# A bidirectional RWKV-7 recurrence in 64x64 tiles, one head on each half of the partitions, both directions in one pass, with the serial chain issued between the next pair's matmul rounds

## Chip, cores and metric

The kernel runs on one core of one Trainium2 chip. The metric is the device time of the whole kernel in microseconds, the median of several runs. The kernel computes two transformer blocks in one launch; the change touches one part of the first block.

## The reference, cut to the part that the change touches

The first block mixes its tokens with a recurrence that runs over S = 512 tokens forwards and backwards. There are 8 heads of width 64. Each head carries a 64x64 state.

```python
def wkv7_scan(r, w, k, v, kk, a, reverse):
    def step(state, inp):
        ...
        sa = jnp.einsum('bhvk,bhk->bhv', state, -kk_t)
        state = (state * w_t[:, :, None, :]
        ...
        out = jnp.einsum('bhvk,bhk->bhv', state, r_t)
        return state, out
```

The mixer adds up the outputs of the two directions, which have decays and rates of their own but share r, v and kk. Behind it come an output projection, a feed-forward layer that gathers rows from large tables, and a second block of attention and a convolution; none of that is changed.

## The kernel before

The sequence is cut into NCH = 8 chunks of C = 64 tokens. Within a chunk the recurrence is turned into matrix products (a chunkwise form in which a 64x64 triangular matrix is inverted by repeated squaring), which don't depend on other chunks. Between chunks a chain of 8 steps remains: state(n+1) = M2(n) state(n) + C2(n), and out(n) = M1(n) state(n) + C1(n). Everything is in full float32.

`recurrence` (L547) is called twice, once for each direction (L1240), and does `_chunks` and then `_chain`.

`_chunks` (L578) goes over PR = 4 pairs of heads. A pair's two heads lie in 128x128 block-diagonal matrices, so that one matmul of 128 rows by 128 columns does both, with half of its products being zero times zero. For a pair there are ROUNDS = 14 rounds of matmuls (L802 to L869), and each round is issued for two halves of four chunks (i = 0, 1). The two halves alternate: while TensorE (PE in the profile) works on one half's round, VectorE (DVE, L715 to L771) and ScalarE (ACT, L784 to L812) take the results of the other half's round out of PSUM, masked, added, subtracted or copied, into SBUF, where the round after next finds its operands. TensorE's wait ahead of each half's round is for the evictions of the same half's round before:

```python
                        if n >= 2:
                            pe.wait_ge(dve_round, signals(DVE_IDLE, n - 2))
                            pe.wait_ge(act_round, signals(ACT_IDLE, n - 2))
```

Rounds 6, 8 and 10 hold one matmul a chunk ("short rounds"), the other rounds two to four. Every matmul is one call `mm` (L829), transposes are calls of `pe.transpose` (L839, L843, L845, L867).

What feeds a pair: SyncE's queue brings `fed` (decay, beta, kappa). `sum_up` on VectorE scans the decay (L704) and subtracts (L707), `grow_up` on ScalarE takes three exponentials (L777 to L779), and `prepare` (L614 to L633) multiplies them into the E tiles and M1. `prepare` runs on VectorE for the first pair, ahead of everything, and on GpSimd (POOL) for the other three, during the pair before. Ahead of the first pair VectorE also clears the block-diagonal tiles (L710, L711).

`_chain` (L893) begins when the chunks of all pairs are through. A step has 4 matmuls with M2 (L900) and 4 with M1 (L906), one for each pair, and VectorE adds C2 (L919) and C1 (L924); the next step needs the state that L919 writes. In the reverse direction C1 first takes up the forward direction's output (L915).

`chip.ident` is a 128x128 identity, `chip.stack2` two 64x64 identities on top of each other. `chip.ps` is PSUM, 8 banks of 128 partitions by 512 floats.

The functions that the diff touches are these, with the line numbers that the profile uses:

Of the kernel before, what the change touches and what calls it, by code (L numbers as in the profile page):

```python
# [546 lines left out]
def recurrence(nc, chip, b, A, rev):  # L547

    with ExitStack() as ctx:
        sb = lambda name, shape: ctx.enter_context(buffer(nc, name, shape, F32))
        M1 = sb("M1", [P, PR, NCH, P])
        M2 = sb("M2", [P, PR, NCH, P])
        C1 = sb("C1", [P, NCH, PR, HS])  # L560
        C2 = sb("C2", [P, NCH, PR, HS])
        with ExitStack() as inner:
            _chunks(nc, chip, b, A, rev, M1, M2, C1, C2, lambda n, s: inner.enter_context(buffer(nc, n, s, F32)))
        _chain(nc, chip, b, rev, M1, M2, C1, C2, sb)


ROUNDS = 14
DVE_IDLE = (8, 10)
ACT_IDLE = (6, 11, 12, 13)
# [8 lines left out]
def _chunks(nc, chip, b, A, rev, M1, M2, C1, C2, sb):  # L578
    E = {n: sb("E" + n, [P, NCH, P]) for n in ("alpha", "beta", "kappa", "beta_end", "kappa_end", "v")}
    cum = sb("cum", [P, S])  # L580
    grow = sb("grow", [P, 3, S])
    start = sb("chunk_start", [P, S])
    strict = sb("strict", [P, P])
    incl = sb("incl", [P, P])
    near = sb("near", [P, 2, P])
    far = sb("far", [P, 2, P])
    pend = sb("chunk_decay", [P, 2, NCH])
    blk = M2[:, 0, 0, :]
    fed = sb("fed", [P, 2, 3, S])
    B = []  # L590
    for i in range(2):
# [3 lines left out]
        w = B[-1]  # L595
        whole = w["DD"][:].rearrange("p u f -> p (u f)")
        w["Dn"] = whole[:, 0:4 * P].rearrange("p (u f) -> p u f", u=4)
        w["Dm"] = whole[:, 4 * P:8 * P].rearrange("p (u f) -> p u f", u=4)
        w["WA"] = whole[:, 0:4 * (HS + P)].rearrange("p (u f) -> p u f", u=4)
        w["RT"] = w["BT"]  # L600
    ps = chip.ps
    with stage(nc, "mask_step", "start_ready", "masks_ready", "summed", "grown", "prepared", "pe_round",
               "dve_round", "act_round", "v_step", "fed0", "fed1") as \
            (mask_step, start_ready, masks_ready, summed, grown, prepared, pe_round, dve_round, act_round,
             v_step, fed0, fed1):
        ends = 0 if rev else C - 1
# [4 lines left out]
        def wait_fed(eng, g):  # L611
            eng.wait_ge((fed0, fed1)[g % 2], 16 * (g // 2 + 1))

        def prepare(eng, done, g):  # L614


            eng.wait_ge(grown, 3 * g + 3)
# [9 lines left out]
            done.wait()  # L627
            done(eng.tensor_copy(pend[:, g % 2, :], grow[:, 0, ends:S:C]))
            done.wait()
            end = pend[:, g % 2, :].rearrange("p (c o) -> p c o", o=1).to_broadcast([P, NCH, P])  # L630
            eng.tensor_tensor(E["beta_end"][:], E["beta"][:], end, ALU.mult).then_inc(prepared, 1)
            eng.tensor_tensor(E["kappa_end"][:], E["kappa"][:], end, ALU.mult).then_inc(prepared, 1)

        def bc(m):
            return m.rearrange("p (o f) -> p o f", o=1).to_broadcast([P, 4, P])

        def banks(i, k, w=P):
            if w == P:
                return ps[:, 4 * i + k, :].rearrange("p (u f) -> p u f", u=4)
            return ps[:, 4 * i + k:4 * i + k + 2, :].rearrange("p b (u f) -> p (b u) f", u=2)  # L640

        def quad(i, k, u, w):
            if w == P:
                return ps[:, 4 * i + k, u * P:(u + 1) * P]
            return ps[:, 4 * i + k + u // 2, (u % 2) * 2 * P:(u % 2) * 2 * P + w]

        with nc.Block() as block:
            @block.gpsimd
            def _(pool):
                done = Steps(pool, mask_step)  # L650
# [2082 lines left out]
```

## Time and profile before

| what | value |
|---|---|
| time, median of 3 runs | 4214.49 us (4205.32 to 4226.21) |
| profiled execution, its span | 4219.5 us |
| TensorE busy over the span | 2899.0 us (69%) |
| VectorE busy | 2273.1 us (54%) |
| ScalarE busy | 934.2 us (22%) |
| GpSimd busy | 1497.4 us (35%) |
| the recurrence, both directions | 556.70 us of the span |

The profiled execution is a run of its own. Its span lies 5.0 us above the median of the three timed runs and inside their range, so the two can be compared as they stand. The recurrence is about an eighth of the kernel. In the profile MATMUL and LDWEIGHTS (PE and PEld) are counted apart: a float32 matmul is two passes, so one call shows as two MATMUL records and two LDWEIGHTS records, and a transpose as one of each.

### The profile page before, as it was taken

The numbers are of one execution on the slowest core, as the hardware profiler recorded it, in microseconds if no ns is written. First come the engines' busy times: TensorE is split into PE (matmuls) and PEld (weight loads), VectorE is DVE, ScalarE is ACT, GpSimd is POOL, SyncE is SP. The second block draws the span as 40 slices with busy tenths as digits, with TensorE's granted clock in tenths as the row PEclk, the third lists the DMA queues.
The fourth block names the chain that finished last, engine by engine and source line by source line (L and its number), as shares of the span: only waits on it lengthen the run. The fifth ranks groups of instructions, "written<-read, shape, count | busy, mean of one in ns | idle before, by whom it ended". The sixth has DMA issues, their size and how long they took to land. (4 is left out here: it accounts for less than half of the span.)

```text
span 4219.5 us, 39309 instructions
## 1 busy us (share of the span) xinstructions
PE 2899.0 (69%) x12736; PEld 2132.4 (51%) x12736; DVE 2273.1 (54%) x4460; ACT 934.2 (22%) x1606; POOL 1497.4 (35%) x1454
## 2 busy tenths in 40 slices
PE   7689799782049206900970198797799979857998
PEld 6389799671023102300330034655687877546876
DVE  4655554457766776677667623254455322365543
ACT  3322122130012001100210022242333222344332
POOL 0322021036887888788778873000000000000000
PEclk9899799786579658955995599886899989568999
DMA  3200000126899989989998896200222312002222
GB/s 118 104 16 1 23 9 1 60 95 210 299 329 364 327 311 353 359 311 323 363 359 310 317 369 228 78 1 26 88 96 83 91 65 62 30 25 95 99 75 89
DMA packets 188256, 692.29 MB, mean 164 GB/s; under 512 B 21168, under 2 KB 21424, under 8 KB 182256
## 3 DMA queue, kind: packets, MB, share of 16 engines
q0 software_dynamic: 147456, 536.94, 35.1%
q1 hardware_dynamic: 40688, 153.85, 10.7%
q8 instruction: 71, 1.16, 0.1%
q14 instruction: 41, 0.34, 0.0%
HBM read 681.24 MB, written 9.47 MB: 164 GB/s over the span
## 5 line engine op out<-in xcount | busy, mean ns | idle before, releaser
L1701 PE MATMUL ps<-row_ring,diag 128*128 128x512 f32 x1536 | 693.8, 605 | 900.5 <-ACT diag L1660 871.1
L1701 PEld LDWEIGHTS ps<-row_ring,diag 128*128 128x128 f32 x1536 | 284.2, 192 | 1310.5 <-ACT diag L1660 906.0
L1536 DVE CUSTOM_DVE_ANT_0 row_ring<-row_ring,h 128x1024 f32<-128x1024 f32 x512 | 627.3, 1227 | 221.1 <-DMA row_ring<-in_peer_u_dram,idx_now 211.2
L1515 POOL DMA_INDIRECT row_ring<-in_peer_u_dram,idx_now x512 | 625.5, 1222 | 146.0 <-issue 136.9
L1202 POOL TENSOR_TENSOR x_res<-x_res,post_normed 128x1024 f32<-128x1024 f32 x8 | 18.6, 2346 | 1612.6 <-DVE post_normed L1189 1612.6
L1515 POOL DMA_INDIRECT row_ring<-in_peer_v_dram,idx_now x512 | 526.5, 1028 | 145.7 <-issue 135.6
L1547 DVE SCALAR_TENSOR_TENSOR x_res<-row_ring,coef,x_res 128x1024 f32<-128x1024 f32 x128 | 164.7, 1287 | 327.5 <-DMA row_ring<-in_peer_v_dram,idx_now 327.5
L164 PE MATMUL ps<-h_parts,up_parts 128*128 128x512 f32 x704 | 276.1, 392 | 15.3 <-DVE up_parts L176 15.3
L165 PE MATMUL ps<-h_parts,up_parts 128*128 128x512 f32 x704 | 275.4, 391 | 0.0
L166 PE MATMUL ps<-h_parts,up_parts 128*128 128x512 f32 x704 | 275.3, 391 | 0.0
L1660 ACT ACTIVATE diag<-ident,coef 128x128 f32<-128x128 f32 x384 | 149.4, 400 | 501.9 <-PE ps L1701 496.3
L176 DVE TENSOR_TENSOR stream_w_parts<-row_ring,stream_w_parts 128x1024 fp32r<-128x1024 f32 (+1 forms) x80 | 96.8, 1212 | 296.6 <-ACT stream_w_parts L171 296.6
L164 PE MATMUL ps<-stream_w_parts,stream_x_parts 128*128 128x512 f32 x512 | 204.8, 400 | 27.3 <-DVE stream_x_parts L176 27.3
L164 PE MATMUL ps<-h_parts,w_parts 128*128 128x512 f32 x496 | 197.7, 399 | 24.5 <-DVE w_parts L176 16.7
L176 DVE TENSOR_TENSOR up_parts<-up_ring,up_parts 128x2048 fp32r<-128x2048 f32 x44 | 100.7, 2292 | 205.8 <-ACT up_parts L171 205.8
L165 PE MATMUL ps<-stream_w_parts,stream_x_parts 128*128 128x512 f32 x512 | 203.6, 398 | 0.0
L166 PE MATMUL ps<-stream_w_parts,stream_x_parts 128*128 128x512 f32 x512 | 202.9, 396 | 0.0
L165 PE MATMUL ps<-h_parts,w_parts 128*128 128x512 f32 x496 | 196.4, 396 | 0.0
L166 PE MATMUL ps<-h_parts,w_parts 128*128 128x512 f32 x496 | 196.1, 395 | 0.0
L1652 ACT ACTIVATE coef<-dots 128x128 f32<-128x128 f32 x4 | 1.2, 310 | 861.2 <-DVE dots L1539 861.2
L164 PEld LDWEIGHTS ps<-h_parts,up_parts 128*128 128x128 f32 x704 | 133.2, 189 | 43.2 <-DVE up_parts L176 15.8
L171 ACT ACTIVATE stream_w_parts<-row_ring 128x1024 fp32r<-128x1024 f32 (+1 forms) x80 | 83.6, 1047 | 316.6 <-PE ps L166 303.2
(468 smaller groups left out, 5758.4 us busy)
## 6 DMA issues: line engine op xcount, KB each, us to landing
up_ring<-in_ffn_w_up_dram SPq DMA_DIRECT2D x44, 1024.0 KB, 4.8
row_ring<-in_ffn_w_down_dram SPq DMA_DIRECT2D x44, 512.0 KB, 3.5
w_ring<-in_w_in_dram SPq DMA_DIRECT2D x20, 512.0 KB, 3.5
w_ring<-in_peer_wq_dram SPq DMA_DIRECT2D x16, 512.0 KB, 3.5
row_ring<-in_peer_u_dram,idx_now POOLq DMA_INDIRECT x512, 6.0
row_ring<-in_peer_v_dram,idx_now POOLq DMA_INDIRECT x512, 6.2
w_ring<-in_od_w_qk_dram SPq DMA_DIRECT2D x16, 512.0 KB, 3.6
fed<-rwkv_scratch SPq DMA_DIRECT2D x8, 768.0 KB, 4.9
```

Of the source, the lines that this page charges most:

```text
L164: pe.matmul(out, a[0], b[0], start=start, stop=False, skip_group_check=skip)
L165: pe.matmul(out, a[0], b[1], start=False, stop=False, skip_group_check=skip)
L166: return pe.matmul(out, a[1], b[0], start=False, stop=stop, skip_group_check=skip)
L171: return act.activation(parts[0], src, ACT.Copy)
L176: return dve.tensor_tensor(parts[1], src, parts[0].bitcast(F32), ALU.subtract)
L1202: pool.tensor_tensor(chip.x[:, t, :], chip.x[:, t, :], y[:, t, :], ALU.add).then_inc(added, 1)
L1515: pool.indirect_dma_start(ring[:, s, :], None, A["peer_u"] if kind == "u" else A["peer_v"], bass.IndirectOffsetOnAxis(ap=now[:, s:s + 1], ...
L1536: dve.tensor_tensor_reduce(ring[:, s, :], ring[:, s, :], h2[:, t, :], 1.0, 0.0, ALU.mult, ALU.add, dots[:, s:s + 1]).then_inc(u_used, 1)
L1547: dve.scalar_tensor_tensor(out=chip.x[:, t, :], in0=ring[:, s, :], scalar=coef[:, t, bass.ds(i * RING + s, 1)], in1=chip.x[:, t, :], op0=A ...
L1652: act.activation(coef[:, t, :], dot[:, t, :], ACT.Gelu).then_inc(gelu_done, 1)
L1660: act.activation(diag[:, s, :], chip.ident[:], ACT.Copy, scale=coef[:, t, bass.ds(i * RING + s, 1)]).then_inc(diag_ready, 1)
L1701: last = pe.matmul(chip.ps[:, bank + b2, :], diag[:, s, :], ring[:, s, b2 * 512:(b2 + 1) * 512], start=False, stop=False, skip_group_check ...
```

## The change

There is one call of `recurrence` for both directions, and `_chunks` and `_chain` are gone into it.

- **Tiles.** Everything is [128 partitions, 8 chunks, 64 columns]: head h of a pair lies on partitions 64h to 64h+63, and no tile is block-diagonal. `mm` now issues two matmuls of 64 rows by 64 columns, one for each head, on the upper and the lower half of the partitions; both write the same PSUM bank, each on its own half of the partitions. The four transposes are now matmuls with a 64x64 identity, in full float32. Rounds 11 and 12 have 128 moving columns, all others 64.
- **Directions in lockstep.** The two halves of a round (i = 0, 1) are now the two directions of the same pair, with all 8 chunks each, in place of four chunks each of one direction. There are 4 pairs in all in place of 4 in each direction. The two directions' contributions to the output are summed in one PSUM bank (`out_bank`).
- **Chain.** The chain of a pair is 7 steps for both directions together (the first state is zero, so step 1 reads C2 itself). The chains of the first three pairs are issued behind rounds 1 to 7 of the pair that follows; the last pair's stands alone at the end. Its adds are `step_on` on VectorE; its outputs add up in `out_bank`, which is copied to `b.out` once for each pair.
- **Feeding.** `prepare` works on whole tiles (6 multiplies and one small copy) with no clearing of tiles ahead; it runs on VectorE for pair 0, direction 0, and on GpSimd for the seven others. GpSimd also multiplies the decays into a diagonal tile PI, which VectorE waits for in round 12. M1 has three buffers, so that a pair's chain can still read it.
- **Evictions.** They are as many for a pair of heads as before, one for each i and operand, and move as many elements, but each covers 8 chunks of both heads of one direction, where it covered 4 chunks with their zero blocks. So a pair's two directions need one set of them in place of two.

How the instructions move. First TensorE at the end of a pair, rounds 10 to 13; before, x8 is two halves of four chunks, with both heads in one matmul (`ps` is PSUM, the other names are the operand tiles of the code; `DD` is the tile whose first part is WA):

```order
L829 MATMUL ps<-Fn_5,BT_5 128x128 x8
L829 MATMUL ps<-XA_5,R_5 128x192 x8
L829 MATMUL ps<-QB_5,DD_5 128x256 x8
L829 MATMUL ps<-V_5,Qv_5 128x64
L829 MATMUL ps<-DD_5,QB_5 128x64
L829 MATMUL ps<-V_5,kT_5 128x64
L829 MATMUL ps<-DD_5,QB_5 128x64
```

and the same place of the changed kernel, eight chunks and two directions:

```order
L827 MATMUL ps<-Fn_5,BT_5 64x64 x32
L827 MATMUL ps<-XA_5,R_5 64x128 x32
L827 MATMUL ps<-QB_5,WA_5 64x128 x32
L827 MATMUL ps<-V_5,Qv_5 64x64 x2
L827 MATMUL ps<-WA_5,QB_5 64x64 x2
L827 MATMUL ps<-V_5,kT_5 64x64 x2
L827 MATMUL ps<-WA_5,QB_5 64x64 x2
```

A call that was one instruction is two, for both heads, each with half the rows and half the columns; x32 is 2 directions of 8 chunks of 2 heads.

Next TensorE in the changed kernel in rounds 5 to 7 of the second pair, where the first pair's chain stands between the rounds:

```order
L827 MATMUL ps<-R_5,Dm_5 64x64 x2
L827 MATMUL ps<-states,M_5 64x64 x8
L827 MATMUL ps<-R_5,Dm_5 64x64 x32
L827 MATMUL ps<-states,M_5 64x64 x8
L827 MATMUL ps<-R_5,Fm_5 64x64 x2
L827 MATMUL ps<-Fm_5,R_5 64x64 x2
```

A step of the chain (`states,M`, 8 matmuls) now comes behind the second direction's round, ahead of the first direction's next one; before, these stood behind all pairs, as rows of `_chain`.

Last VectorE at the start of the second pair's rounds. Before:

```order
L727 TENSOR_TENSOR DD_5<-ps,near 128x512
L728 TENSOR_TENSOR Fn_5<-ps,far 128x512
L729 TENSOR_TENSOR DD_5<-ps,near 128x512
L730 TENSOR_TENSOR Fm_5<-ps,far 128x512
L732 TENSOR_TENSOR R_5<-ident,DD_5 128x512
L733 TENSOR_TENSOR QB_5<-ps,incl 128x4x128
```

and after:

```order
L740 TENSOR_TENSOR Dn_5<-ps,masks 128x512
L741 TENSOR_TENSOR Dm_5<-ps,masks 128x512
L742 TENSOR_TENSOR Fm_5<-ps,masks 128x512
L744 TENSOR_TENSOR QB_5<-ps,masks 128x8x64
L745 TENSOR_TENSOR R_5<-stack_0,Dn_5 128x512
L744 TENSOR_TENSOR QB_5<-ps,masks 128x8x64
L745 TENSOR_TENSOR R_5<-stack_0,Dn_5 128x512
L721 TENSOR_TENSOR states<-ps,C_5 128x128
L747 TENSOR_TENSOR BT_5<-ps,masks 128x512
```

The instructions cover 512 elements a partition as before, but all of them useful; one add of the chain (L721) has come in behind each of the rounds 1 to 6.

The diff, cut to its core:

```diff
+ROUNDS = 14
+DVE_IDLE = (8, 10, 13)
+ACT_IDLE = (6, 12)
+STEPS = NCH - 1
...
-        M1 = sb("M1", [P, PR, NCH, P])
-        M2 = sb("M2", [P, PR, NCH, P])
...
-        _chain(nc, chip, b, rev, M1, M2, C1, C2, sb)
...
-        B.append({n: sb(f"{n}{i}", [P, 4, w]) for n, w in (
-            ("DD", 2 * P), ("Fn", P), ("Fm", P), ("QB", 2 * P), ("BT", P), ("Qv", P), ("kT_", P),
-            ("V", HS), ("XA", HS + P), ("R", P))})
...
+        E = {n: sb("E" + n, [P, 2, NCH, C]) for n in ("alpha", "beta", "kappa", "beta_end", "kappa_end")}
+        M1 = sb("M1", [P, 3, 2, NCH, C])
...
+        B = [{n: sb(f"{n}{i}", [P, NCH, w * C]) for n, w in
+              (("Dn", 1), ("Dm", 1), ("Fn", 1), ("Fm", 1), ("R", 1), ("QB", 2), ("BT", 1), ("Qv", 1), ("kT_", 1),
+               ("V", 1), ("XA", 2), ("WA", 2))} for i in range(2)]
+        ps = chip.ps
+        out_bank, chain_bank = ps[:, 6, :].rearrange("p (u f) -> p u f", u=NCH), ps[:, 7, :]
...
-            bb, kd = fed[:, g % 2, 1, :], fed[:, g % 2, 2, :]
-            for dst, s_, w in ((E["alpha"][:], b.kk[:, g, :], 2), (E["beta"][:], bb, 1),
-                               (E["kappa"][:], kd, 1), (M1[:, g], b.rT[:, g, :], 0)):
-                for h in range(2):
-                    r = slice(h * HS, (h + 1) * HS)
-                    done(eng.tensor_tensor(dst[r, :, r], chunked(s_[r]), chunked(grow[r, w, :]), ALU.mult))
-            for h in range(2):
-                r = slice(h * HS, (h + 1) * HS)
-                done(eng.tensor_copy(E["v"][r, :, r], chunked(b.vT[r, g, :])))
...
+        def at(n, i):
+            return n if i == 0 else NCH - 1 - n
...
+            def prepare(eng, done, g, i):
...
+                done(eng.tensor_tensor(E["alpha"][:, i], chunked(b.kk[:, g, :]), chunked(grow[:, i, 2, :]), ALU.mult))
+                done(eng.tensor_tensor(E["beta"][:, i], chunked(bb), chunked(grow[:, i, 1, :]), ALU.mult))
+                done(eng.tensor_tensor(M1[:, g % 3, i], chunked(b.rT[:, g, :]), chunked(grow[:, i, 0, :]), ALU.mult))
+                done(eng.tensor_tensor(E["kappa"][:, i], chunked(kd), chunked(grow[:, i, 1, :]), ALU.mult))
+                end = pend[:, i, :].rearrange("p (c o) -> p c o", o=1).to_broadcast([P, NCH, C])
+                done(eng.tensor_tensor(E["beta_end"][:, i], E["beta"][:, i], end, ALU.mult))
+                eng.tensor_tensor(E["kappa_end"][:, i], E["kappa"][:, i], end, ALU.mult).then_inc(ready[i], 1)
...
+                            pool.wait_ge(ready[i], g + 1)
+                            if g:
+                                pool.wait_ge(dve_round, signals(DVE_IDLE, ((g - 1) * ROUNDS + 12) * 2 + i))
+                            end = pend[:, i, :].rearrange("p (c o) -> p c o", o=1).to_broadcast([P, NCH, C])
+                            pool.tensor_tensor(PI[:, i], bc(chip.stack2[:]), end, ALU.mult).then_inc(decay_ready, 1)
+                        pool.wait_ge(decay_ready, 2 * g + 2)
...
+                    def step_on(g, n):
+
+                        dve.wait_ge(chained, STEPS * g + n)
+                        if n < NCH - 1:
+                            state = chain_bank[:, 0:2 * HS].rearrange("p (i v) -> p i v", i=2)
+                            dve.tensor_tensor(st[:, n + 1], state, C2[:, n], ALU.add).then_inc(state_ready, 1)
+                        else:
+                            dve.tensor_copy(b.out[:, :, g, :], out_bank).then_inc(out_taken, 1)
...
+                                    rho = M1[:, g % 3, i]
+                                    done(dve.tensor_tensor(rho, rho, banks2(i)[:, :, 0:C], ALU.add))
+                                    dve.wait_ge(decay_ready, 2 * g + i + 1)
+                                    fin = dve.tensor_tensor(M2[:, i], banks2(i)[:, :, C:2 * C], PI[:, i], ALU.add)
+                                if r not in DVE_IDLE:
+                                    fin.then_inc(dve_round, 1)
+                            if g and 1 <= r < NCH:
+                                step_on(g - 1, r)
+                    for n in range(1, NCH):
+                        step_on(PR - 1, n)
...
-                                    last = mm(quad(i, 0, u, 256)[:, 0:HS + P], X("R"), X("XA"))
-                                elif r == 12:
-                                    last = mm(quad(i, 0, u, 256), w["WA"][:, u, HS:HS + P], X("QB"))
...
-                                    o1 = ps[:, 4 * i, u * HS:(u + 1) * HS]
-                                    mm(o1, X("Qv"), X("V"), stop=False)
-                                    mm(o1, w["QB"][:, u, 0:P], w["WA"][:, u, 0:HS], start=False)
-                                    o2 = ps[:, 4 * i + 1, u * HS:(u + 1) * HS]
-                                    mm(o2, X("kT_"), X("V"), stop=False)
-                                    last = mm(o2, w["QB"][:, u, P:2 * P], w["WA"][:, u, 0:HS], start=False)
-                            last.then_inc(pe_round, 1)
-
-
...
+                    def mm(dst, lhsT, rhs, **flags):
+                        for h in range(2):
+                            r = slice(h * HS, (h + 1) * HS)
+                            last = pe.matmul(dst[r], lhsT[r], rhs[r], **(flags or dict(start=True, stop=True)))
+                        return last
+
+                    def chain(g, n):
+
+                        if n > 1:
+                            pe.wait_ge(state_ready, (STEPS - 1) * g + n - 1)
+                        for i in range(2):
+                            c = at(n, i)
+                            now = C2[:, 0, i, :] if n == 1 else st[:, n, i, :]
+                            if n < NCH - 1:
+                                mm(chain_bank[:, i * HS:(i + 1) * HS], M2[:, i, c, :], now)
+                            last = mm(out_bank[:, c, :], M1[:, g % 3, i, c, :], now, start=False, stop=True,
+                                      skip_group_check=True)
+                        last.then_inc(chained, 1)
+
...
+                        for r in range(ROUNDS):
+                            for i in range(2):
+                                n = (g * ROUNDS + r) * 2 + i
+                                if r == 0:
+                                    pe.wait_ge(ready[i], g + 1)
+                                if n >= 2:
+                                    pe.wait_ge(dve_round, signals(DVE_IDLE, n - 2))
+                                    pe.wait_ge(act_round, signals(ACT_IDLE, n - 2))
...
+                                    X = lambda name, half=0: w[name][:, u, half * C:(half + 1) * C]
+                                    if r == 0:
+                                        mm(q(0), be, al)
+                                        mm(q(1), al, be)
+                                        last = mm(q(2), al, I)
...
+                                        last = mm(banks2(i)[:, u, :], X("R"), w["XA"][:, u, :])
+                                    elif r == 12:
+                                        last = mm(banks2(i)[:, u, :], X("WA", 1), w["QB"][:, u, :])
+                                    elif r == 13:
+                                        mm(out_bank[:, u, :], X("Qv"), X("V"), start=i == 0 and u == 0, stop=False,
+                                           skip_group_check=True)
+                                        mm(out_bank[:, u, :], X("QB"), X("WA"), start=False, stop=False,
+                                           skip_group_check=True)
+                                        to = bank(i, 0)[:, at(u, i), :]
+                                        mm(to, X("kT_"), X("V"), start=True, stop=False)
+                                        last = mm(to, X("QB", 1), X("WA"), start=False, stop=True)
+                                last.then_inc(pe_round, 1)
+                            if g and 1 <= r < NCH:
+                                chain(g - 1, r)
+                    pe.wait_ge(act_round, signals(ACT_IDLE, PR * ROUNDS * 2 - 1))
+                    for n in range(1, NCH):
+                        chain(PR - 1, n)
...
-        for rev in (False, True):
-            recurrence(nc, chip, b, A, rev)
+        recurrence(nc, chip, b, A)
```

## Rows read from the trace of the kernel before

**Rows 1.** the page: span, and busy time of each engine

```profile
span 4219.5 us, 39309 instructions
...
PE 2899.0 (69%) x12736; PEld 2132.4 (51%) x12736; DVE 2273.1 (54%) x4460; ACT 934.2 (22%) x1606; POOL 1497.4 (35%) x1454
```

**Rows 2.** stretches: length, PE, PEld, DVE, ACT, POOL busy (count), clock, DMA, GB/s

```profile
201.30:221.80 20.50, 0.00 (x0) 0.00 (x0) 17.02 (x22) 2.95 (x4) 7.02 (x16) 0.51 0.21 77
221.80:453.00 231.20, 217.62 (x1792) 209.56 (x1792) 120.77 (x215) 52.45 (x89) 46.02 (x39) 0.99 0.03 8
453.00:479.20 26.20, 25.01 (x120) 24.82 (x120) 6.58 (x16) 0.00 (x0) 0.00 (x0) 0.52 0.00 1
...
201.30:758.00 556.70, 485.65 (x3824) 469.02 (x3824) 290.70 (x505) 109.51 (x185) 106.06 (x110) 0.91 0.04 12
287.00:342.00 55.00, 51.95 (x433) 50.07 (x432) 28.70 (x52) 13.50 (x23) 15.34 (x13) 1.00 0.00 1
```

**Rows 3.** timeline of PE: start, duration, line, out<-in, rows*columns, shape, count

```profile
256.58 0.39 PE L829 MATMUL ps<-Fm,R 128*128 128x128 f32 x2
256.80 0.39 PE L829 MATMUL ps<-R,Fm 128*128 128x128 f32 x2
...
269.68 3.72 PE L829 MATMUL ps<-QB,DD 128*128 128x256 f32 x16
...
273.76 0.39 PE L829 MATMUL ps<-DD,QB 128*128 128x64 f32 x2
273.98 0.39 PE L829 MATMUL ps<-V,kT 128*128 128x64 f32 x2
```

**Rows 4.** timeline of PE: one head's logits, then two heads' logits

```profile
2828.79 0.79 PE L1817 MATMUL ps<-dkT,dqT 64*128 64x128 f32 x2
...
3737.57 0.80 PE L2348 MATMUL ps<-od_qk 64*128 64x128 f32 x4
```

**Rows 5.** clock in the stretches of those two

```profile
2827.00:2829.00 2.00, 2.00 (x8) 1.33 (x8) 0.78 (x4) 0.82 (x4) 0.00 (x0) 0.50 0.00 0
3737.50:3738.50 1.00, 0.87 (x5) 0.51 (x4) 0.96 (x3) 0.08 (x1) 0.00 (x0) 0.50 0.00 0
```

**Rows 6.** weight loads by form, 96 and 128 columns wide

```profile
L2041 PEld LDWEIGHTS ps<-cT,w_uq 128*96 128x96 f32 x32 | 5.2, 163 | 8.7 <-issue 7.6 <-ACT rope_turn L2060 1.1
...
L829 PEld LDWEIGHTS ps<-R,DD 128*128 128x128 f32 x192 | 26.9, 192 | 1.6 <-DVE XA L746 1.6
```

**Rows 7.** timeline of a short round: matmuls, then what waits

```profile
259.93 1.06 PE L829 MATMUL ps<-DD 128*128 128x128 f32 x8
...
260.74 0.68 DVE L751 TENSOR_TENSOR Fn<-ident,ps 128x512 f32<-128x512 f32 x1
...
261.47 1.16 PE L829 MATMUL ps<-DD 128*128 128x128 f32 x8 [0.48 <-DVE Fn L751]
```

**Rows 8.** VectorE, ScalarE, GpSimd by line, first direction

```profile
L742 DVE TENSOR_TENSOR R<-R,ps 128x512 f32<-128x512 f32 x16 | 11.0, 688 | 20.1 <-PE ps L829 19.7
...
L704 DVE TENSOR_TENSOR_SCAN cum<-chunk_start,fed 128x512 f32<-128x512 f32 x3 | 3.6, 1215 | 0.0
...
L790 ACT ACTIVATE DD<-ps 128x512 f32<-128x512 f32 x32 | 19.1, 597 | 57.0 <-PE ps L829 57.0
...
L623 POOL TENSOR_TENSOR Ebeta<-fed,grow 64x512 f32<-64x512 f32 x6 | 7.7, 1279 | 0.4
```

**Rows 9.** timeline of two steps of the chain, first direction

```profile
455.87 1.92 PE L900 MATMUL ps<-states,M 128*128 128x64 f32 x8
...
457.58 1.91 PE L906 MATMUL ps<-states,M 128*128 128x64 f32 x8
...
459.29 1.91 PE L900 MATMUL ps<-states,M 128*128 128x64 f32 x8
```

**Rows 10.** timeline of the recurrence's start

```profile
208.88 1.16 DVE L704 TENSOR_TENSOR_SCAN cum<-chunk_start,fed 128x512 f32<-128x512 f32 x1
...
212.57 1.41 DVE L623 TENSOR_TENSOR Ealpha<-kkT,grow 64x512 f32<-64x512 f32 x2 [1.80 <-ACT grow L779]
```

More of the change, by code:

```diff
@@ new lines, in recurrence, with bc, mask, bank @@
+def recurrence(nc, chip, b, A):
+    with ExitStack() as ctx:
+        sb = lambda name, shape: ctx.enter_context(buffer(nc, name, shape, F32))
+        fed = sb("fed", [P, 2, 3, S])
+        cum = sb("cum", [P, 2, S])
+        grow = sb("grow", [P, 2, 3, S])
+        start = sb("chunk_start", [P, 2, S])
+        pend = sb("chunk_decay", [P, 2, NCH])
+        E = {n: sb("E" + n, [P, 2, NCH, C]) for n in ("alpha", "beta", "kappa", "beta_end", "kappa_end")}
+        M1 = sb("M1", [P, 3, 2, NCH, C])
+        M2 = sb("M2", [P, 2, NCH, C])
+        PI = sb("decay_diag", [P, 2, NCH, C])
+        C2 = sb("C2", [P, NCH, 2, HS])
+        st = sb("states", [P, NCH, 2, HS])
+        masks = sb("masks", [P, 8, C])
+        wide = sb("wide_masks", [P, 3, P])
+        UP, LO, BLK, UP_INCL, LO_INCL, NEAR_UP, NEAR_LO, FAR = range(8)
+        far2 = sb("far_lower", [P, C])
+        B = [{n: sb(f"{n}{i}", [P, NCH, w * C]) for n, w in
[3 more added lines that the diff above has]
+        out_bank, chain_bank = ps[:, 6, :].rearrange("p (u f) -> p u f", u=NCH), ps[:, 7, :]
+        def bc(m):
+            return m.rearrange("p (o f) -> p o f", o=1).to_broadcast([P, NCH, C])
+        def mask(i, what):
+            if what == "strict":
+                return bc(masks[:, LO if i else UP, :])
+            if what == "incl":
+                return bc(masks[:, LO_INCL if i else UP_INCL, :])
+            if what == "near":
+                return bc(masks[:, NEAR_LO if i else NEAR_UP, :])
+            if what == "near_turned":
+                return bc(masks[:, NEAR_UP if i else NEAR_LO, :])
+            return bc(masks[:, FAR, :] if i else far2[:])
+        def bank(i, k):
+            return ps[:, 3 * i + k, :].rearrange("p (u f) -> p u f", u=NCH)
+        def banks2(i):
+            return ps[:, 3 * i:3 * i + 2, :].rearrange("p b (u f) -> p (b u) f", f=2 * C)
@@ L634, in bc @@
[L634 to L645, printed above, removed]
@@ L835, in _ @@
                                 if r == 0:
-                                    mm(quad(i, 0, u, 256)[:, 0:P], be, al)
-                                    mm(quad(i, 0, u, 256)[:, P:256], be, rh)
-                                    mm(q(2), al, be)
-                                    last = pe.transpose(q(3), al, chip.ident[:])
+                                    done(dve.tensor_tensor(w["Dn"][:], bank(i, 0), mask(i, "near"), ALU.mult))
+                                    done(dve.tensor_tensor(w["Dm"][:], bank(i, 1), mask(i, "near_turned"), ALU.mult))
@@ L840, in _ @@
+                                    fin = dve.tensor_tensor(w["Fm"][:], bank(i, 1), mask(i, "far_turned"), ALU.mult)
                                 elif r == 1:
-                                    mm(quad(i, 0, u, 256)[:, 0:P], ka, al)
-                                    mm(quad(i, 0, u, 256)[:, P:256], ka, rh)
-                                    last = pe.transpose(q(2), E["beta_end"][:, c, :], chip.ident[:])
+                                    done(dve.tensor_tensor(w["QB"][:, :, 0:C], bank(i, 0), mask(i, "incl"), ALU.mult))
```

459 lines of the change are left out of this document (184 added, 275 removed).

## The prediction

> **What bounds the kernel now.** I read the page's busy times first [rows 1]: TensorE is busy 69% of a span of 4219.5 us, an average over stages of different kinds, so it says little of this one. The windows come next [rows 2]. The recurrence runs from 201.3 to 758.0, 556.7 us, with TensorE busy 485.65, VectorE 290.70 and ScalarE 109.51. One direction is 20.50 us of set-up with TensorE at zero, 231.20 us of rounds with TensorE busy 94% at a granted clock of 0.99, and 26.20 us of chain at 0.52. In a piece of rounds (287 to 342, a pair of heads in one direction) TensorE is busy 51.95 of 55.00 us, VectorE 28.70, ScalarE 13.50, GpSimd 15.34. So TensorE sets the rounds, and what counts is how long a matmul keeps it.
>
> The timeline gives that pace [rows 3]. Records overlap, so I take the distance of starts: 256.58 to 256.80 is 0.22 us for one float32 matmul of 128x128 (two passes), 0.112 a pass. A matmul that moves only 64 columns but loads 128 also takes 0.22 (273.76 to 273.98), and one that moves 256 takes 3.72 / 16 = 0.2325 a pass. So a pass costs about the larger of its loaded and its moved columns, 0.112 for 128.
>
> The only stalls in the rounds are at short rounds [rows 7]: the second half's eight records last 1.06 us and the next ones wait 0.48 us for VectorE's L751, an eviction of 0.68. Per pair TensorE is idle 55.00 - 51.95 = 3.05 us [rows 2]. The chain's two rows of eight records take 1.91 us each at the low clock, 3.4 us from step to step (455.87 to 459.29) [rows 9].
>
> **The change, part by part.** I count in units of one `mm`: a float32 matmul of 64x64 for both heads, four MATMUL records. The rounds hold 3+3+3+2+3+3+1+2+1+2+1+1+1+4 = 30 `mm` a chunk, times 8 chunks, 2 directions, 4 pairs: 1920; rounds 11 and 12 move 128 columns, so their 128 count twice: 2048 units. The chain has 104 more, 78 between rounds and 26 at the end.
>
> *Price of a unit, the term that decides.* Two questions. Is a pass that loads 64 and moves 64 columns half as long as one of 128? Loads of fewer columns are shorter: 163 ns for 96, 192 for 128 [rows 6], and the pace follows the larger of the two widths [rows 3], so 0.056, an extrapolation, since nothing in this trace is 64 by 64. And do the two heads overlap? The nearest rows are two attention logits [rows 4]: one head on 64 partitions takes 0.79 us for two records, and two heads on the two halves of the partitions, four records, 0.80 us, at the same granted clock of 0.50 [rows 5]. That is two heads in the time of one, though they write different PSUM banks and here the heads write one bank, on different partitions. Both yes: a unit is 2 passes of 0.056 = 0.112 us. Both no: 4 passes of 0.112 = 0.448. Those are the ends; one yes gives 0.224. I take 0.112, because both nearest rows point there.
>
> A rule of the Trainium skill speaks against it. TensorEngine Tiling (Array Packing), section Restrictions and Gotchas, says that different row tiles cannot access the same PSUM bank at the same time; both heads here do. The rows above have two heads in two banks, so no run here shows it yet. By the rule the heads would run one behind the other, which is the second rival's time.
>
> *Rounds.* 2048 x 0.112 = 229.4 us, where 2 x 231.2 stood.
>
> *Chain between rounds.* 78 x 0.112 = 8.7 us on TensorE. Its adds on VectorE (128 elements) stand behind round r's evictions and ahead of round r+1's, and the state is needed a whole round later, so they lie under the matmuls. With that cover gone it would cost a wait of about a step each, 18 x 1 us.
>
> *Stalls.* A short round for one direction is 8 units x 0.112 = 0.90 us, as long as a half's was (8 passes of 0.112), and its eviction has 512 elements a partition as before, so the 3 us a pair recur; `sum_up` (scan 1215 ns [rows 8]) now stands twice in VectorE's order instead of once, ahead of rounds 3 and 5. 4 us a pair, 16 in all. Bounds: 0 and 30.
>
> *VectorE, ScalarE, GpSimd.* For a pair and both directions VectorE has the evictions of what was one direction, less the small diagonal products, plus a second `sum_up` and six adds: about 31 us of a pair's 61 (its evictions are 0.69 each [rows 8]). ScalarE gets parts of rounds 11, 13, 5 and three more exponentials: 13.5 becomes about 18. `prepare` on GpSimd is six multiplies of 512 elements at 1.28 us [rows 8], twice, with two products for PI: 18 us, between round 3 of a pair and the next pair's start some 47 us later. All are hidden. PI's second part waits until VectorE has round 12 done, but is needed a pair later. SyncE's loads wait for `prepare` and have most of a pair for them.
>
> *Start.* 20.50 us twice [rows 2]. The second goes. In the first the scan starts at 208.88, 7.6 us in, and `prepare` at 212.57, 3.7 us later, needing 9.2 us to 221.8 with its half-tile products [rows 10]. With clearing gone and seven whole-tile products at about 0.7, less at the front and 5 behind: about 15 us. The first matmuls run at half clock, about 3 us more. 18 in all; bounds 12 and 24.
>
> *Tail.* The chains of 26.2 and 27 us go. In their place stand 7 steps of 4 units at the low clock, 4 x 0.224 = 0.9 us, and a VectorE add with its hand-overs, 0.8: 12 us. Bounds 8 and 20.
>
> *Sum.* 229.4 + 8.7 + 16 + 18 + 12 = 284 us for 556.7: 273 less. Against the profiled 4219.5 this is 3947; the median of the runs is 5 us lower, so I say **3945**. Nothing behind the recurrence changes, and its output is ready at its end as before, so the gain passes on in full.
>
> **The rivals.** In general the time is 4219.5 - 556.7 + 2126 x (unit) + 36 to 46 us for stalls, start and tail; a hundredth of a us a unit is 21.3 us. Break-even is a unit of 0.245.
>
> *1. Partial overlap.* Each record costs something that doesn't shrink with columns, or loads get in each other's way: a unit of 0.15, 361 us for the recurrence, about 4020. For: there are 7680 records where 2 x 1792 stood [rows 2], in half the time, so four times as many per us. Against: [rows 4] show no loss. 0.12.
>
> *2. Heads one behind the other, or half the clock.* The shared bank, or a granted clock of 0.5 in the rounds, makes a unit 0.224: 476 + 36 = 512 us, 45 less than before, about 4172. For: the rows with two heads side by side have separate banks, and the clock is 0.50 where TensorE waits often [rows 2, 5]. Against: the rounds hold TensorE as busy as before, and those gave 0.99. 0.12.
>
> *3. Same or slower: a price for each record.* If a 64-wide pass costs as much as a 128-wide one, because what limits the pace is a cost for each load and matmul, and the heads don't overlap, a unit is 0.448 and the recurrence 988 us: 4650. In between, four records at 0.08 are 0.32: 4375. It decides from 0.061 a record on. For: that 64 moved columns cost as much as 128 in [rows 3] can be read as a fixed cost for each pass instead of the load's width. Against: the 0.80 us of four records beside 0.79 of two [rows 4]. No change at all is a narrow case of this, a unit between 0.235 and 0.255. Slower 0.13, same 0.05.
>
> The Trainium skill has a rule that lands there: TensorE: Matmul & The Clock Gate, section Step-by-step: what each phase is for, puts about 62 ns of microcode on each MATMUL when hardware decode is off. By it a unit is 4 x 0.062 = 0.248 (an estimate from that page), 563 us and about 4226, no change; whether it is off here no row shows, as records never follow each other faster than that in [rows 3].
>
> **How the numbers follow.** Forecast 0.58, partial overlap 0.12, serial heads or half clock 0.12, same 0.05, slower 0.13. The forecast's own range is 3905 (stalls, start and tail at their low ends, a little off the pace) to 3990 (a unit of 0.13). The range that holds 8 in 10 has to reach over both faster rivals: 3905 to 4190. All cases up to the second rival are faster by over 0.5% (21 us, about what measuring this kernel can tell from no change): 0.82 faster, 0.05 same, 0.13 slower.
>
> **What would show it.** The windows of the changed kernel: rounds of about 61 us a pair, clock near 1.0, VectorE near half busy. In the timeline of TensorE the starts of one unit's two heads nearly together and units 0.112 apart; 0.22 with one head behind the other is the second rival, 0.45 the third. Chain rows between rounds 1 and 7 with no wait for L721; a start of 15 to 18 us and a tail of about 12. The prediction is wrong above all if units don't come at 0.112, next if VectorE or ScalarE, with half the time for the work of a direction, is waited for in long rounds too.

## Result and the profile after

The changed kernel takes 3939.49 us (median of 4 runs, 3925.38 to 3942.29) beside 4219.58 for the kernel before on the same chip: a ratio of 0.9346 (95% interval 0.9312 to 0.9379). Its profiled execution has a span of 3940.3 us, 279.2 less than the 4219.5 of before [rows 1]. A second set of five runs gave 0.9344 (0.9318 to 0.9369). Page, changed kernel:

```profile
span 3940.3 us, 47276 instructions
...
PE 2667.3 (68%) x17008; PEld 1920.5 (49%) x17008; DVE 2106.8 (53%) x4150; ACT 903.5 (23%) x1558; POOL 1457.5 (37%) x1417
```

The same windows as in [rows 2]: start, rounds, last chain, the recurrence, and 200 us of rounds.

```profile
202.00:217.50 15.50, 0.00 (x0) 0.00 (x0) 9.77 (x11) 4.62 (x7) 10.64 (x20) 0.51 0.28 102
217.50:474.85 257.35, 252.58 (x7992) 251.37 (x7992) 112.02 (x177) 74.39 (x130) 59.60 (x54) 0.98 0.08 22
474.85:483.20 8.35, 4.53 (x104) 3.58 (x104) 2.44 (x7) 0.06 (x2) 0.01 (x1) 0.94 0.01 2
202.00:483.20 281.20, 257.11 (x8096) 254.95 (x8096) 124.23 (x195) 79.07 (x138) 70.25 (x74) 0.96 0.09 26
...
240.00:440.00 200.00, 196.66 (x6303) 195.87 (x6301) 90.09 (x143) 60.23 (x106) 53.25 (x48) 0.99 0.07 20
```

281.2 us stand where 556.7 stood: 275.5 of the 279.2 us come from the recurrence, and the other 3.7 are less than the runs of one kernel differ by. TensorE is busy 98% of the rounds at a clock of 0.98, VectorE 44%. TensorE's timeline in a long round is to be compared with [rows 3]; x4 is one unit, two passes for each head:

```profile
244.81 0.28 PE L827 MATMUL ps<-Dn,Dm 64*64 64x64 f32 x4
244.92 0.28 PE L827 MATMUL ps<-Dm,Dn 64*64 64x64 f32 x4
...
251.34 0.28 PE L827 MATMUL ps<-R,Dm 64*64 64x64 f32 x4
```

56 units lie between the first start and the last: 6.53 / 56 = 0.1166 us a unit. What TensorE waits for in the recurrence (total, times, longest):

```profile
PE ps L827 <- DVE Ekappa_end L637: 17.4, 1, 17.4
...
PE ps L827 <- issue: 2.6, 2, 2.0
...
PE ps L827 <- DVE states L721: 2.5, 6, 0.5
...
PE ps L827 <- DVE Fn L757: 1.1, 4, 0.4
```

The first is the start, L721 is waited for in the last chain only, and L757 is the short rounds' eviction. "issue" is a wait for nothing that the profile shows. The last chain's steps, 1.075 us apart:

```profile
476.13 0.68 PE L827 MATMUL ps<-states,M 64*64 64x64 f32 x16 [0.49 <-DVE states L721]
477.21 0.68 PE L827 MATMUL ps<-states,M 64*64 64x64 f32 x16 [0.39 <-DVE states L721]
```

### The profile page after: what moved, and what is told of

Same layout as the page of the kernel before. It is cut to its first block and busy times, and to the rows that moved or that the text cites. A ratio compares the mean times of both kernels' runs of the same rounds, so it can differ in the third digit from the quotient of the medians.

```text
span 3940.3 us, 47276 instructions
## 1 busy us (share of the span) xinstructions
PE 2667.3 (68%) x17008; PEld 1920.5 (49%) x17008; DVE 2106.8 (53%) x4150; ACT 903.5 (23%) x1558; POOL 1457.5 (37%) x1417
## 5 line engine op out<-in xcount | busy, mean ns | idle before, releaser
L1502 POOL DMA_INDIRECT row_ring<-in_peer_u_dram,idx_now x512 | 635.6, 1241 | 146.1 <-issue 137.0
L164 PEld LDWEIGHTS ps<-h_parts,up_parts 128*128 128x128 f32 x704 | 133.5, 190 | 43.0 <-DVE up_parts L176 15.1
```

Source lines behind the costliest of these rows:

```text
L164: pe.matmul(out, a[0], b[0], start=start, stop=False, skip_group_check=skip)
L1502: pool.indirect_dma_start(ring[:, s, :], None, A["peer_u"] if kind == "u" else A["peer_v"], bass.IndirectOffsetOnAxis(ap=now[:, s:s + 1], ...
```

## Experiments

A time given without an interval is one run; the changed kernel's own nine runs lie between 3921.21 and 3948.18 us, so differences of some 20 us between such times say nothing, and the traces decide there.

Two theories say why a unit costs 0.117 us. **W**: a pass costs the wider of its loaded and moved columns, and the two heads run side by side. **R**: nothing overlaps, a narrow record is simply short. Both fit the profile above.

**The price by itself.** A stage behind the recurrence with streams like these (`lo`, `hi` are partitions 0 to 63 and 64 to 127):

```diff
+                    for k in range(N):
+                        pe.matmul(at(k, 1, lo, HS), x(k, lo, HS), x(k, lo, HS), **go)
+                        pe.matmul(at(k, 1, hi, HS), x(k, hi, HS), x(k, hi, HS), **go)
```

> The changed kernel with a stage behind the recurrence that only measures TensorE: streams of 48 float32 matmuls each, on ones, into PSUM that nobody reads, at the high clock (160 full-size matmuls stand ahead of each half). Theory W (a pass costs the wider of its loaded and its moved columns, and the two heads overlap), in us a matmul of two passes: load 128 move 128: 0.224; load 128 move 64: 0.224; load 64 move 128: 0.224; load 64 move 64: 0.112; 64 rows, load 64 move 64: 0.112; load 32 move 32: 0.056. Two heads next to each other in one bank: 0.112 for both; in two banks 0.112 too; 64 loaded and 128 moved, both heads: 0.224. One head for 48 matmuls and then the other: 0.112 each, so 0.224 for a unit. Theory R (no overlap at all; a narrow record is short by itself, some 0.029, whatever stands next to it): one head alone 0.058, heads apart 0.117 a unit like heads together. Theory B (one bank hinders the heads): two banks faster than one bank.

The streams (min, median, max ns of a record; first and last start; shape, load first):

```profile
L946 PE MATMUL ps<-probe x96: 275/275/275, 521.6 to 532.2; 128*128 128x128 f32 x96
L948 PE MATMUL ps<-probe x96: 222/275/275, 532.3 to 542.9; 128*128 128x64 f32 x96
L950 PE MATMUL ps<-probe x96: 272/273/323, 543.1 to 553.5; 128*64 128x128 f32 x96
L952 PE MATMUL ps<-probe x96: 219/222/222, 553.6 to 559.1; 128*64 128x64 f32 x96
L954 PE MATMUL ps<-probe x96: 218/218/267, 559.3 to 564.9; 64*64 64x64 f32 x96
L956 PE MATMUL ps<-probe x96: 196/196/217, 565.0 to 568.0; 128*32 128x32 f32 x96
...
L960 PE MATMUL ps<-probe x96: 218/218/267, 604.1 to 609.7; 64*64 64x64 f32 x96
L961 PE MATMUL ps<-probe x96: 218/218/267, 604.1 to 609.7; 64*64 64x64 f32 x96
L963 PE MATMUL ps<-probe x96: 218/218/218, 609.7 to 615.3; 64*64 64x64 f32 x96
L964 PE MATMUL ps<-probe x96: 218/218/218, 609.8 to 615.3; 64*64 64x64 f32 x96
...
L969 PE MATMUL ps<-probe x96: 216/218/218, 625.8 to 631.4; 64*64 64x64 f32 x96
L971 PE MATMUL ps<-probe x96: 218/218/267, 631.2 to 636.8; 64*64 64x64 f32 x96
```

Last start less first start, over 47.5 matmuls: 0.223 us with 128 wide on both sides, 0.223 for load 128 and move 64, 0.219 for load 64 and move 128, 0.116 for 64 and 64, 0.118 for the same on 64 rows, 0.063 for 32 and 32. So the wider side counts, and a record at 32 columns is shorter again, which leaves no price a record in the way at 64. L960 and L961 are the two heads in turn in one bank: both streams in the same 5.6 us, as with two banks (L963, L964). One head after the other (L969, L971) takes twice that, and one head alone costs 0.118 (L954) where R says 0.058. W holds, and one bank for two heads costs nothing.

**One head only.**

```diff
-                        for h in range(2):
+                        for h in range(1):
```

> Leaves out part of the computation: every matmul of the second head in the recurrence, so TensorE has half of the records and the other half of the partitions is evicted stale. Theory W (the heads overlap): the second head was free, so the unit stays near 0.117 us, TensorE's rounds stay 257 us and the time 3939. Theory R (records one behind the other): the unit falls to 0.058, TensorE needs 125 us, the evictions of VectorE (112 us) come to be waited for, rounds of about 150, time about 3835.

4139.8 us, 200 more than the changed kernel with half of its matmuls. The time is in the clock, in the same 200 us of rounds as above:

```profile
240.00:440.00 200.00, 200.00 (x1750) 200.00 (x1749) 51.41 (x79) 35.91 (x63) 32.69 (x32) 0.50 0.05 17
```

R is out also with the clock taken in: at half the clock its 0.058 would be 0.117, and a one-head matmul takes 0.21 us. But W's 3939 missed too: with one quarter of the array at work the granted clock stays at 0.50 though TensorE doesn't rest in this stretch. W had said nothing of the clock.

**Is it how much of the array works?** As before, but each matmul over all 128 rows:

```diff
-                            last = pe.matmul(dst[r], lhsT[r], rhs[r], **(flags or dict(start=True, stop=True)))
+                            last = pe.matmul(dst[r], chip.stack2[:], rhs, **(flags or dict(start=True, stop=True)))
```

> Like the kernel with one head, as many matmuls and as wide (64 loaded, 64 moved), but each over all 128 rows of the array and into 64 output partitions, so that half of the array's cells hold an operand where a quarter did; the loaded operand is always the pair of 64x64 identities, so that values stay finite. It leaves out the computation (each product is a sum of the two heads' right sides). If the low clock of the one-head run comes from how much of the array works, this one has a granted clock near 1 in the rounds, a unit of 0.117 us and a time near 3935. If it comes from the number or the kind of records (two per unit in place of four), the clock stays at 0.50 and the time near 4140.

3937.31 us:

```profile
240.00:440.00 200.00, 198.70 (x3221) 198.04 (x3219) 90.26 (x144) 61.13 (x108) 53.31 (x48) 1.00 0.06 18
```

As many matmuls, as wide, as busy: with half of the array at work the clock is 1.00, with a quarter it stayed at 0.50. (The loaded operand is another one here, a pair of identities, and a version with the kernel's own loaded operands gave no measurement; that it is not the operand that helps is likely, not shown.) That doesn't mean that a quarter always runs at the low clock: the streams of the probe with one 64x64 matmul at a time (L954, and L969 with L971, 11 us together) came right behind fuller ones, and their granted clock was 1.00.

**Heads apart.** Chunks within heads, in place of heads within chunks:

```diff
-                                for u in range(NCH):
+                                for h, u in [(h, u) for h in range(2) for u in range(NCH)]:
+                                    heads[:] = [h]
```

> Same matmuls, another order: within a round all chunks of head 0, then all chunks of head 1. Theory W with overlap only between neighbours in the stream: a unit goes from 0.117 to 0.224, 2048 units, +220 us, about 4160. Theory R, or an overlap that reaches over a whole round: no change, 3939 (within 10).

4470.09 us, ratio 1.0636 (1.0596 to 1.0676): most of the overlap is lost as W has it, and the clock with it, 530 us in place of 220:

```profile
240.00:440.00 200.00, 200.00 (x1980) 200.00 (x1980) 27.20 (x40) 19.39 (x34) 16.34 (x16) 0.50 0.03 9
```

The 1980 records are 13% more than one head's 1750: around each switch from one head to the other the halves still run side by side for some 0.5 us (264.27 to 264.76, then one head alone to 269.02). Order alone turns a 6.5% gain into a 6.4% loss. Three steps between the two orders tell how far the heads' streams may stand apart:

> The changed kernel with the order between the two others: within each chunk all matmuls of head 0, then all of head 1. Model: in-order starts, each head's half of the array busy 0.117 us a matmul, the other half free. Then rounds of one or two matmuls a chunk stay at 0.117 a unit, those of three take 4/3, round 13 (four) 6/4: 39 in place of 32, x 239 / 32: +52 us, about 3990, if the clock stays at its high level. If the clock falls as in the run with the heads apart: +250 or more.

> The heads' streams further apart: two chunks of head 0, then two of head 1, up to 6 matmuls (12 passes) one behind the other in long rounds. If the two halves of the array run ahead of each other only over a few records, the heads overlap in part: a unit of 0.14 to 0.18 in the long rounds, 50 to 130 us more. If they reach over a whole round, none.

> The same with four chunks, up to 12 matmuls apart. A short reach: most of the way to the kernel with the heads apart, its low clock included (+300 us or more). A reach of a whole round: none, and then the heads apart lost for another reason.

3934.1, 4028.79 and 4117.73 us. Windows 240 to 440, in this order:

```profile
240.00:440.00 200.00, 198.19 (x6194) 197.09 (x6190) 88.26 (x140) 59.43 (x105) 53.27 (x48) 1.00 0.06 20
```

```profile
240.00:440.00 200.00, 199.01 (x4515) 198.44 (x4513) 65.03 (x103) 45.02 (x80) 35.18 (x35) 0.94 0.07 19
```

```profile
240.00:440.00 200.00, 199.77 (x3380) 199.50 (x3379) 49.12 (x76) 35.80 (x63) 30.64 (x30) 0.80 0.06 18
```

My model of starts in program order, with its +52 us for the first, was wrong: with three matmuls of one head ahead of three of the other the streams still run side by side (6194 records in 200 us for 6303). At two chunks 28% of the records are gone, at four 46%, part of it by the clock. The two-chunk kernel's 98 us more than the 3931.24 of the changed kernel's second set are a short reach as expected (50 to 130); the four-chunk kernel's 186 are neither the 300 of a short reach nor nothing: its clock was 0.80 and not 0.50. Starts in the first of the three, where program order is three matmuls of one head (`M,Ebeta`, `stack,Ebeta_end`, `stack,Ekappa_end`), then the other's:

```profile
230.29 0.22 PE L827 MATMUL ps<-M,Ebeta 64*64 64x64 f32 x1
230.29 0.22 PE L827 MATMUL ps<-stack,Ebeta_end 64*64 64x64 f32 x1
230.35 0.22 PE L827 MATMUL ps<-M,Ebeta 64*64 64x64 f32 x1
230.35 0.22 PE L827 MATMUL ps<-stack,Ekappa_end 64*64 64x64 f32 x1
```

Two different matmuls, one on each half, start together every 0.06 us. `M,Ebeta` starts at 230.29, ahead of the other head's `stack,Ekappa_end` at 230.35, which stands before it in the program: each half goes on by itself.

**The matmuls alone, in the kernel before.** Its `mm` issues the two diagonal blocks, the chain's matmuls are split in the same way, transposes become matmuls, all else stays (`cols` picks head h's columns):

```diff
-                                    return pe.matmul(dst, lhsT, rhs, start=start, stop=stop)
+                                    for h in range(2):
+                                        r = slice(h * HS, (h + 1) * HS)
+                                        last = pe.matmul(cols(dst, h), lhsT[r, r], cols(rhs, h), start=start, stop=stop)
+                                    return last
```

> The kernel before with one part of the change: each 128x128 block-diagonal matmul becomes two 64x64 matmuls on its diagonal blocks, transposes become matmuls; tiles, evictions, directions one after the other and the chain behind stay. Theory T (the matmuls are most of the gain, but evictions come close): a pair and direction has 256 units x 0.117 = 30 us on TensorE beside 28.7 us on VectorE where it had 55, so about 33; 8 x 33 = 264 where 2 x 231 stood, and the chains' steps 1.9 for 3.4, about 24 less in all: -220, ratio to before 0.948. Rival V (VectorE is waited for in every round, since the work per eviction is half): 40 to 45 us a pair, -120 to -150, ratio 0.965 to 0.972. What then lacks to the changed kernel's 0.935 is what lockstep, the chain's place and the single start are worth.

4053.21 us, ratio 0.9627 (0.9603 to 0.9652). The recurrence ends at 599 in place of 758: some 158 us of the 275 come from the matmuls alone. Rounds of the first direction, then TensorE's waits:

```profile
222.70:379.00 156.30, 123.54 (x3649) 117.19 (x3650) 112.29 (x198) 51.76 (x88) 46.02 (x39) 0.99 0.05 13
```

```profile
PE ps L831 <- DVE QB L733: 32.7, 16, 2.1
...
PE ps L831 <- DVE Fn L751: 7.7, 16, 0.5
PE ps L831 <- DVE M L762: 7.6, 8, 0.9
```

A direction's rounds take 165 us (222.7 to 388.1, 231.2 before) and TensorE is busy 79% of them, not 94%: VectorE's work per direction is what it was, and it is now waited for. A pair takes 41 us, within rival V's 40 to 45; the time is 155 us below the kernel before, a little more than V's 120 to 150 and far from T's 220. The other 117 us come with the rest of the change: 73 of them in the rounds (2 x 165.4 beside 257.35), where one set of evictions now serves both directions, the others at the starts and in the chains. No run takes the 73 apart; they also hold the lighter round 0 of the next experiment.

**VectorE's load in round 0.** Three more evictions into free tiles, as many as before:

```diff
+                                    done(dve.tensor_tensor(w["WA"][:, :, 0:C], bank(i, 0), mask(i, "near"), ALU.mult))
+                                    done(dve.tensor_tensor(w["WA"][:, :, C:2 * C], bank(i, 0), mask(i, "near"), ALU.mult))
+                                    done(dve.tensor_tensor(w["Fn"][:], bank(i, 1), mask(i, "near"), ALU.mult))
```

> The changed kernel with VectorE's work in round 0 as it was before: six evictions of 0.69 us for each i in place of three (the three more write tiles that are free then, the result is the same). If the missing stalls of the rounds come from the lighter round 0 (before, TensorE waited for L733, the last of six, at every pair), TensorE now waits again ahead of round 1: VectorE has 3.7 us for each direction beside 24 units x 0.117 = 2.8, so 1 to 2 us a pair, 4 to 8 us in the rounds of 257. Rival (stalls vanished for another reason, or VectorE catches up): under 1 us.

TensorE waits again, 6.2 us within the 4 to 8 expected:

```profile
PE ps L830 <- DVE Fm L745: 6.2, 8, 1.1
```

The recurrence's last copy (L723) comes at 486.4, where two traces of the changed kernel have it at 482.0 and 479.6. The time, 3936.46 us, can't tell this.

**The chain behind its own pair.**

```diff
-                            if g and 1 <= r < NCH:
-                                chain(g - 1, r)
-                    pe.wait_ge(act_round, signals(ACT_IDLE, PR * ROUNDS * 2 - 1))
-                    for n in range(1, NCH):
-                        chain(PR - 1, n)
+                        pe.wait_ge(act_round, signals(ACT_IDLE, (g + 1) * ROUNDS * 2 - 1))
+                        for n in range(1, NCH):
+                            chain(g, n)
```

> Undoes one part: each pair's chain stands behind its own pair's round 13, and not between the next pair's rounds. Theory of the prediction (the chain between rounds costs TensorE only its 26 units a pair, 3.0 us, and its adds are hidden): three more chains of 8.4 us with about 1 us of waiting ahead, less 3.0 us each: +19 us, about 3958. Rival (its adds on VectorE hold up evictions in the rounds, so the chain already costs waits there): less than +10 us.

3951.57 us, ratio 0.9392 (0.9363 to 0.9421) beside 0.9346. The intervals overlap, so the traces have to tell. The last copy of the recurrence (L723), changed kernel first:

```profile
482.00 0.69 DVE L723 COPY hT<-ps 128x512 f32<-128x512 f32 x1 [0.55 <-PE ps L827]
```

```profile
494.75 0.69 DVE L723 COPY hT<-ps 128x512 f32<-128x512 f32 x1 [0.55 <-PE ps L825]
```

It comes 12.8 us later, 15.1 beside the second trace of the changed kernel, between the two expectations. Its waits show 24 for L721 (9.8 us) where there were 6. The waits that the rival needs, for evictions of rounds 1 to 7 in the changed kernel, aren't there: all its waits for evictions come to 1.4 us (L757 and XA). So the place of the chain is worth 13 to 15 us, less than my 19: the next pair's rounds start without waiting for the chain's last copy.

**A leaner version.** V once for both directions, and TensorE starts on alpha and beta:

```diff
-                                        last = mm(q(2), b.vT[:, g, u * C:(u + 1) * C], I)
+                                        if i == 0:
+                                            last = mm(q(2), b.vT[:, g, u * C:(u + 1) * C], I)
...
+                                if g == 0 and r == 0:
+                                    pe.wait_ge((v_step, p_step)[i], 3)
```

> Two small edits of the changed kernel, same result. (1) Round 2 transposes V once for both directions, since both use the same v: 32 units fewer, 3.7 us at 0.117. (2) TensorE begins the first pair as soon as alpha and beta of its direction are there and waits for the rest of the preparation ahead of round 1: from 212.8 in place of 217.5, 4.5 us. TensorE bounds the rounds and the start is serial, so both should pass on in full: 8 us less than the changed kernel, 0.2%, ratio to before 0.933. Rival (the second direction's preparation on GpSimd, ready at 217 to 222, is what the start waits for next): 4 to 5 us only.

> The changed kernel itself, beside the others of this call: the same ratio to the kernel before as in its first runs, 0.935.

3928.32 us, 0.9335 (0.9318 to 0.9352), beside 3931.24 and 0.9344: not told apart by the timed runs. In the traces TensorE starts at 212.46 in place of 217.16, 4.7 us earlier, and L723 comes at 473.56 in place of 479.60, 6.0 us earlier, or 8.4 beside the other trace of the changed kernel (482.00). As these two differ by 2.4 us, the start is shown to pass on, and whether V's 3.7 us did so in full stays open.

## Why the prediction was right, and where its terms were off

- **Unit price**, the deciding term: 0.112 said, 0.1166 measured, from narrow passes and overlap both, as the stream runs show. On 2126 units this is 10 us more than summed (248 for 238).
- **Stalls**: 16 said, about 5 found (TensorE idle 4.8 us in the rounds, 2.6 of them "issue", 1.4 waits for evictions). The prediction has the only stalls of before at the short rounds, and that reading was wrong: of the 13.6 us in a direction (231.20 - 217.62, [rows 2]) 1.9 were waits for L751 there, and most were waits for L733, the last of VectorE's six operations in round 0, as the waits of before in those rounds have it:

```profile
PE ps L829 <- DVE QB L733: 8.1, 8, 1.2
PE ps L829 <- DVE Fn L751: 1.9, 4, 0.5
```

  The change leaves three there; with six, 6.2 us came back. The 3 us a pair were carried over as a length, and their cause went with the change.
- **Start**: 15.5 us and TensorE's first 5 us at half clock, as said (18), though `prepare` took 6.1 us for some 5: two of its products ran at 1.78 and 1.75 us where 0.7 was said. **Tail**: 12 said, 8.35 found: steps of 1.075 us, not 1.7. The larger part is the clock, 0.94 where I had taken the low one of [rows 9], so four units take 0.47 us for 0.9; the add with its hand-overs takes 0.6 for 0.8.
- The errors, +10, -11 and -4, nearly cancel: 281.2 found for 284 said. That the sum is so close is partly luck; the mechanism, narrow passes side by side, is not.
- **Hidden work**: VectorE 28 us and ScalarE 19 us of a pair's 64, for 31 and 18 said; GpSimd's `prepare` and PI were not waited for after the start. The evictions are not quite as many as the section on the change has it: VectorE's, without feeding and chain, take 91 us for both directions where one direction took 115, ScalarE's 63 where it took 47.
- **Rivals.** Partial overlap (a unit of 0.15) did not come with the heads alternating; it came at two chunks apart. The heads one behind the other did not come either: one bank and two banks both gave 0.118 a unit. The Trainium skill (TensorEngine Tiling (Array Packing), section Restrictions and Gotchas) has it that different row tiles cannot access one PSUM bank at the same time; the traces do not agree where the two heads write different partitions of the bank. The half clock, which I lumped with this rival at 0.12, is real and was nearer than I thought: it came in the two runs in which one head's matmuls ran alone for most of a round. A price for each record that binds at 64 columns is excluded by the stream at 32 columns (0.032 us a record) and by the rounds, with a record every 0.029 us. The Trainium skill (TensorE: Matmul & The Clock Gate, section Step-by-step: what each phase is for) gives 62 ns for each matmul with hardware decode off; by that rule it is not off here.

## What to carry to other kernels

Block-diagonal operands waste half of a pass: two 64x64 matmuls on the two halves of the partitions do both blocks in half the time, if both the loaded and the moved columns shrink and they stand within a few matmuls of each other in the program. Then the evictions must shrink too, or they are waited for at every pair. Estimate a stall again from its cause instead of carrying over its length.

## What the runs showed of the hardware

- A float32 pass cost the wider of loaded and moved columns: 0.112 us at 128, 0.058 at 64, 0.032 at 32 (half of the stream figures above).
- With one 64x64 matmul at a time TensorE's granted clock stayed at 0.50 (1.2 GHz) from 217 to 677 us, TensorE busy 456 of these 460; with half of the array in use, in one matmul or in two side by side, it rose to 1.00 (2.4 GHz) after some 5 us of rounds. Behind fuller work, in the probe, one 64x64 matmul at a time still ran at 1.00 for 11 us.
- Streams on the two halves are not held to the order of the program: with three matmuls of one head ahead of three of the other, matmuls two places apart run side by side, and one starts 0.06 us ahead of the other half's matmul that stands before it. The Trainium skill (TensorE: Matmul & The Clock Gate, section The mechanism) has matmuls start and end strictly in program order; these starts don't, so the measurement decides.
- VectorE's L636 and L637 took 1.78 and 1.75 us where the products ahead of them took 0.68, while GpSimd ran its own `prepare` beside them:

```profile
213.29 0.68 DVE L633 TENSOR_TENSOR Ekappa<-fed,grow 128x512 f32<-128x512 f32 x1
214.01 1.78 DVE L636 TENSOR_TENSOR Ebeta_end<-Ebeta,chunk_decay 128x512 f32<-128x512 f32 x1
215.72 1.75 DVE L637 TENSOR_TENSOR Ekappa_end<-Ekappa,chunk_decay 128x512 f32<-128x512 f32 x1
```

  The form of the operands doesn't explain it: in the kernel before, with GpSimd idle, the same product took 1.22 us for twice the elements. VectorE's L714 likewise took 1.35 us beside GpSimd's L636 (312.06) and 0.69 with GpSimd idle (301.79). That GpSimd's work is the cause is likely; no run varied it.
